# A new order of the projection units in four heads of the second mixer

**Trace summary.** How to read it: one execution, slowest core, us unless ns; L and a number is a source line. 1 busy time by engine, 2 the same in 40 slices (tenths; PEclk the granted TensorE clock), 3 DMA queues, 4 the chain that set the end, 5 groups by cost and what they waited for, 6 DMA issues and landing times.

```text
span 2549.5 us, 50801 instructions; the slowest of 8 cores (2527.6 to 2549.5 us)
## 1 busy us (share of the span) xinstructions
PE 2120.9 (83%) x15114; PEld 1132.1 (44%) x15114; DVE 1340.3 (53%) x2994; ACT 1349.8 (53%) x2954; POOL 1087.4 (43%) x1930
## 2 busy tenths in 40 slices
PE   1887988677779799998878889877776997999898
PEld 0355555454563344443334454554444633444343
DVE  3356666677745722224554576666775455222265
ACT  3467776677766512223435677667776754222243
POOL 3154544643451045544652563564524401455343
PEclk9999998798889899999989999887978988999999
DMA  9969897789969756635946797778998787367144
GB/s 225 133 83 154 127 143 139 129 151 168 147 115 154 133 62 75 75 36 134 198 125 105 110 152 124 129 132 151 157 169 148 100 151 119 38 80 87 54 141 145
DMA packets 970948, 318.52 MB, mean 125 GB/s; under 512 B 925580, under 2 KB 954680, under 8 KB 970296
## 3 DMA queue, kind: packets, MB, share of 16 engines
q1 hardware_dynamic: 828432, 264.52, 54.8%
q0 software_dynamic: 140672, 49.16, 18.4%
q10 hardware_dynamic: 1576, 1.59, 0.3%
HBM read 137.81 MB, written 25.18 MB: 64 GB/s over the span
## 4 chain that ended last, share of the span: by engine, by line
PE 50%; SPq 13%; issue 9%; DVE 8%; DMA 7%; POOL 6%; ACT 5%; DVEq 0%; POOLq 0%; ACTq 0%
PE ps L614 13%; SPq L1695 8%; PE ps L621 7%; DMA arena<-arena 6%; DVE arena L1157 5%; PE ps L690 4%; PE ps L703 3%; PE ps L660 3%; PE ps L633 3%; PE ps L822 3%; PE ps L777 2%; PE ps L696 2%; PE ps L853 2%; ACT arena L984 1%; PE ps L785 1%
## 5 line engine op out<-in xcount | busy, mean ns | idle before, releaser
L1157 DVE TENSOR_SCALAR_CACHE_REDUCE arena<-ps 128x1024 f32<-128x1024 f32 (+7 forms) x512 | 495.2, 988 | 322.2 <-PE ps L829 80.6
L822 PE MATMUL ps<-arena 96*128 96x512 bf16 (+1 forms) x960 | 300.0, 387 | 102.2 <-DVE arena L1157 96.6
L614 PE MATMUL ps<-arena 128*128 128x512 bf16 x1536 | 366.3, 382 | 14.6 <-SPq L581 14.6
L990 ACT ACTIVATE arena<-arena 128x1152 bf16<-128x1152 f32 (+15 forms) x256 | 306.2, 1197 | 125.5 <-DMA arena<-arena 79.0
L984 ACT ACTIVATE arena<-arena 128x1152 bf16<-128x1152 f32 (+15 forms) x256 | 305.7, 1197 | 91.2 <-DVE arena L1157 74.4
L1055 ACT ACTIVATE arena<-ps 128x512 f32<-128x512 f32 x192 | 114.6, 597 | 415.8 <-PE ps L621 415.8
L1328 DVE SCALAR_TENSOR_TENSOR arena<-arena,ps 128x512 f32<-128x512 f32 x192 | 132.1, 688 | 384.5 <-ACT arena L1055 382.9
L1157 DVE TENSOR_SCALAR_CACHE_REDUCE arena<-ps,arena 128x128 f32<-128x128 f32 (+7 forms) x256 | 206.2, 817 | 162.9 <-PE ps L809 61.9
L1477 POOL TENSOR_TENSOR arena<-arena 128x512 f32<-128x512 f32 x96 | 121.8, 1269 | 296.5 <-ACT arena L924 296.1
L703 PE MATMUL ps<-arena 128*128 128x256 bf16 x1536 | 202.2, 290 | 43.9 <-DMA arena<-w_in 20.5
L614 PEld LDWEIGHTS ps<-arena 128*128 128x128 bf16 x1536 | 150.6, 98 | 197.9 <-issue 18.5
(11 more groups left out here) (190 smaller groups left out, 3666.5 us busy)
## 6 DMA issues: line engine op xcount, KB each, us to landing
arena<-w_in POOLq DMA_DIRECT2D x68, 256.0 KB, 7.0
arena<-x SPq DMA_DIRECT2D x32, 512.0 KB, 12.7
arena<-arena SPq DMA_TRANSPOSE x716, 3.8
x_scr<-arena SPq DMA_DIRECT2D x16, 512.0 KB, 3.1
arena<-x_scr SPq DMA_DIRECT2D x16, 512.0 KB, 4.4
out<-arena SPq DMA_DIRECT2D x16, 512.0 KB, 3.9
u_scr<-arena SPq DMA_DIRECT2D x14, 512.0 KB, 3.3
arena<-u_scr SPq DMA_DIRECT2D x14, 512.0 KB, 6.3
```

The lines of the kernel that those rows point to most:

```text
L614: pe.matmul(PS(pg), WG[wb][:, kc, br, :], hT[:, kc, tb * 512:(tb + 1) * 512], start=kc == 0, stop=kc == 7)
L822: mm = pe.matmul(ps[:, 0:b - a], q, kr[hd % 2][p0:p0 + K, a:b], start=True, stop=True)
L990: act.activation(out=PB[slot4(n)][:, 0:N], in_=SB[s_slots(n)[0]][:, 0:N], func=AF.Exp, scale=-1.0, bias=mn[:, 4 * (n % 4) + last:4 * (n % ...
L1157: dve.tensor_scalar(out=buf[:, c0:c0 + w], in0=PSP((pair + 2 * p) % 4)[:, 0:w], scalar1=0.0, scalar2=start, op0=ALU.add, op1=ALU.min, accu ...
```

**Old kernel.**

| | before |
|---|---|
| time, median of 3 runs (us) | 2546.02 (2541.24 to 2600.99) |
| profiled execution, its own time (us) | 2551.3 |
| its span on the slowest core, core 4 (us) | 2549.5 |
| PE busy | 2120.9 us, 83% |
| DVE, ACT, POOL busy | 53%, 53%, 43% |
| issue to landing of a DMA transpose, median | 3.8 us, 716 of them |
| heads 0 to 7 of mixer b in the first layer | from about 470 to 770 us |

**Reference program.**

```python
h = rms_norm(x, norm_pre[l])                      # (B, 2048, 1024)
u = h @ w_in[l]
(a_q, a_k, a_v, a_z, b_q, b_kv, b_kr, b_z, c_q, c_k, c_v, c_z, g) = jnp.split(u, split_points, axis=-1)
...
qm = (rms_norm(b_q, mla_q_norm[l]) @ mla_w_qb[l]).reshape(B, S, 8, 64 + 32)
q_nope, q_rope = qm[..., :64], rope(qm[..., 64:], positions)
kvm = (rms_norm(b_kv, mla_kv_norm[l]) @ mla_w_kvb[l]).reshape(B, S, 8, 64 + 64)
k_nope, v_m = kvm[..., :64], kvm[..., 64:]
ob = mla_attention(q_nope, q_rope, k_nope, rope(b_kr, positions), v_m).reshape(B, S, 512)
...
y = (gates[:, :, 0] * ((oa * jax.nn.silu(a_z)) @ w_br_a[l])
     + gates[:, :, 1] * ((ob * jax.nn.silu(b_z)) @ w_br_b[l])
     + gates[:, :, 2] * ((oc * jax.nn.silu(c_z)) @ w_br_c[l]))
```

**Change tried.** Each job of mixer b is given units in proportion to its columns, as before, but a unit now has a cost: 1 for a unit of queries, keys or values, 5 for any other. In heads 1, 2, 5 and 6 the units also stand in another order: query, gate, key, query, gate, key and so on, with the units of values behind them. The units themselves, their number and their work are the same.

```diff
+def turns(*lists):
+    return [u for row in zip(*lists) for u in row]
...
-    ("b", 1): four("bq", 2) + four("bk", 2) + four("bv", 1) + eight("bz", 1)[:4],
-    ("b", 2): four("bq", 3) + four("bk", 3) + eight("bz", 1)[4:],
+    ("b", 1): turns(four("bq", 2), eight("bz", 1)[:4], four("bk", 2)) + four("bv", 1),
+    ("b", 2): turns(four("bq", 3), eight("bz", 1)[4:], four("bk", 3)),
...
-    ("b", 5): four("bq", 6) + four("bk", 6) + four("bv", 3) + eight("cz", 0)[:4],
-    ("b", 6): four("bq", 7) + four("bk", 7) + eight("cz", 0)[4:],
+    ("b", 5): turns(four("bq", 6), eight("cz", 0)[:4], four("bk", 6)) + four("bv", 3),
+    ("b", 6): turns(four("bq", 7), eight("cz", 0)[4:], four("bk", 7)),
...
             due = min(len(units), int(math.ceil(len(units) * run / total)))
+            if hk[0] == "b":
+                costs = [1.0 if u[0] in ("bq", "bk", "bv") else 5.0 for u in units]
+                due = min(len(units), sum(1 for k in range(len(units)) if sum(costs[:k]) < sum(costs) * run / total))
```

**Estimate beforehand.** The prediction took waits for transposes of probabilities, left unchanged, to set the attention's pace. Gains of 8 us (gate units spread) and 7 us (weights sooner) minus 8 us (late queries and keys), some 7 us less, gave 2539 us, range 2522 to 2558.

**Effect.** Slower: a run takes 2.2% more time than it did.

The changed kernel is slower: the ratio to the kernel before is 1.0225, 95% interval 1.018 to 1.027. In microseconds, two executions took 2599.71 and 2601.82 beside 2546.02 and 2541.24 of before, some 57 us more. (In other executions of either kernel the cores of one die or both ran at a lower granted clock; all comparisons here leave those out.) I had predicted 2539 us, range 2522 to 2558.

What follows compares the result with a forecast made beforehand.

Steps and rivals of the forecast that it cites:

- spreading the gate units wins at most 3.6 us: Heads 1 and 5: gain capped by head 1's 3.6 us excess over head 2; 2 us expected each, 8 us in two layers.
- the transposes of probabilities set the pace and stay as they are: Attention exponentials: they mostly wait for transposes of probabilities, 40.2 us in 26 waits, which the change leaves alone.
- the pace of 34.3 us a head: Heads 2 and 3: both keep 34.3 us, although head 2 has four gate units and head 3 none.
- the load of gate weights behind head 6 starts 3 to 4 us sooner: Behind head 6: gate unit moves ahead of job 14's exponential, so the single-buffered weights load sooner; 7 us gain in two layers.
- late queries hide behind head 6 under the wait for weights: Behind head 6: the estimated 4 us wait for late queries and keys disappears under PE's wait for gate weights.
- late queries cost 4 us behind head 2: After head 2: next head's scores wait 4 us, about one transpose (3.8 us median), for queries and keys; 8 us in two layers.
- a job of slack: Heads 1 and 5: a job of slack absorbs the lateness of queries and keys, so no cost there.
- the strongest way to the other side: All eight head boundaries: late queries stall 4 us each, nothing gained, 32 us more, 2578 us; over 2% slower given 0.02.
- it reaches the end, since a barrier follows: End of attention: the net gain of some 7 us shows in the kernel's total time because a barrier follows.

**Why the prediction was wrong.**

**The main cause.** The loss of some 57 us, 2.25%, has two parts of much the same size. The first is the late fourth query unit: its transpose stands in the SyncE queue behind the transposes of probabilities, and the next head's scores wait for it. Those waits went from 3.1 to 73.7 us. Issuing only these transposes sooner, with every unit left in its place, cut the waits to 22.5 us and gave back 32 us (1.26 points). The second is made by the costs: they put a gate unit between the two pieces of job 0, and another one of heads 1 and 5 right behind a key and a query unit, between the pieces of job 12, where it waits for a PSUM bank and holds up scores. Moving just those units gave back 26 us (1.04 points), and both edits together brought the kernel to 1.0012 of the time before. Which part is the larger is not shown, as the intervals overlap. In the second part the clock has a share: the gate units of job 12, and those of job 0 in heads 2 and 6, took 3.2 to 3.6 us in seven of eight places, at the lower clock for most of that time, instead of 1.91. How much of the 26 us that is, no run tells.

The new order without the costs measured 0.998 of the time before, and the costs without the new order 1.0015. The first number hides a loss: with that order alone PE's scores wait 65.5 us for queries as well, and head 2 takes 46.1 instead of 34.3 us, but heads 1 and 5 get 5.6 and 4.5 us shorter and pay for it. With the costs added these two heads lose what they had won and 9 to 12 us more in the first layer. The new order with the transposes issued sooner and without the costs was not run.

**Step by step.**

- That spreading the gate units wins at most 3.6 us, and likely 2, each in heads 1 and 5, as the transposes of probabilities set the pace and stay as they are. Wrong for this change: head 1 up to job 14 (its last long one) went from 33.4 to 33.8 us, and its end got worse. The bound was too low as well: with the new order and the old rule head 1 took 32.3 us and head 5 32.6, 5.6 and 4.5 us less than before. And the pace of 34.3 us a head was no floor: the exponentials of heads 1 to 6 in the first layer waited 38.2 us for transposes of probabilities before and 14.1 us in the change, and head 3 took 30.0 us.
- That the load of gate weights behind head 6 starts 3 to 4 us sooner, 7 us in two layers. It did start 3.3 us sooner. With the old order and the new costs, where queries are early, the gap behind head 6 (from job 14's exponential to the next head's first) fell from 19.3 and 18.7 us to 16.9 and 17.0. That is 4.1 us of the forecast 7, although the load started 4.8 and 4.1 us sooner: in the first layer it took 8.2 us to land instead of 5.7. In the change the gain was swallowed: PE waited 15.0 us for the queries there, and the gap grew to 22.5 us. That late queries hide behind head 6 under the wait for weights was wrong the other way round: the wait for queries is the longer one.
- That late queries cost 4 us behind head 2, about one transpose, and nothing in heads 1 and 5, which have a job of slack. This step failed, and it decides the case. The mechanism was right at one boundary of four in a layer, and priced too small there: the gap behind head 2 grew by 11.2 us, and 8.1 us of the 16.3 went when only the transposes were issued sooner. The price was one transpose at the page's median of 3.8 us. The queries took 9.6 us from issue to landing behind head 2, 3.7 of them because a load of gate weights was beside it, and were issued 3.6 us after job 14's exponential had begun. The slack of head 1 was counted from the job of the unit and not from the place of its transpose: evicted at 521.9 us, issued at 533.9. The gaps behind heads 1 and 5 grew by 8.5 and 8.6 us. Behind head 1 3.4 us went with the sooner transposes and 4.7 us with the gate units moved, so there the queries are the smaller part.
- Left out altogether: what the costs do inside a job. A unit is due as soon as the share of the units ahead of it is reached, its own cost comes afterwards, so a dear unit follows hard on the cheap ones in front of it. That is why key, query and gate unit come within one job and the two banks run out: PE's gate units waited 20.9 us for keys to be evicted, and 1.7 us with the order alone.
- That the strongest way to the other side is a stall of 4 us at all eight boundaries of the two layers, 2578 us. The direction was right, and it was given far too small a chance. The gap grew at all eight, by 8 to 12 us behind heads 1, 2 and 5 and by 3 behind head 6, and the kernel came out at 2600 us.
- That it reaches the end, since a barrier follows: right. Heads 1 to 6 together grew by 33.0 and 28.8 us in the two layers, the kernel by some 57.

**What to carry to other kernels.**

Where a unit of work feeds an in-order queue, its slack ends where its transfer stands in that queue, not at the job it is computed in: follow it by eviction, issue and landing before moving it later, and take the landing time from the crowded places, not from the median. In a fill-in scheme by cost, look at where inside a job a dear unit lands: keep it from following hard on other units that share its buffers, and from between two parts of a job whose results other engines wait for. (Charging a unit before it is placed would be one way; it was not run.) Two halves of a change can each look harmless and cost 2% together, so test them apart, and look in each half for a loss that a gain covers.

**What was not expected.**

The query transpose took 9.6 us beside the gate weight load and 5.9 us without it. Even behind a wait of 3.4 us PE started again at a granted clock of 0.50, and a gate unit that takes 1.91 us at full clock took 3.61. On the other side, a stall is paid back in part: head 3, behind one of 13.5 us, ran in 30.0 us instead of 34.3, in both the changed kernel and the one with the order alone (30.7). And the waits do not add up to time: with the key units ahead of the query and gate units PE waited 87.5 us for queries, 14 us more than in the change, and the kernel was 1.2% faster.
